# Hybrid decoder trunk on 8 cores: value projections two halves later, keys ahead of the context's end in the prologue, squares added over chunks before they are summed

## The chip, the cores and the metric

The kernel is one program that runs on the 8 NeuronCores of one Trainium2 chip (a die holds cores 0 to 3, the other 4 to 7). The cores do not talk to each other. A core has five engines with a queue of instructions each, which meet only at semaphores: TensorE (PE: matrix products and transposes), VectorE (DVE), ScalarE (ACT), GpSimd (POOL) and SyncE (SP, which here issues nearly all DMAs). The metric is the time of one execution in device microseconds on the slowest core, as a median of several runs.

## The reference, cut to what matters

One layer of a decoder trunk over 2048 tokens of width 1024, all in float32: a norm, one input projection for three groups of heads, their mixers, a norm per head, an output projection, and a gated MLP.

```python
h = rmsnorm(x, norm1_g)                       # x * rsqrt(mean(x*x) + eps) * g
proj = h @ w_in                               # 1024 -> 2*256 + 3*512 + 256 columns
y_a = chunked_sgu(gelu(a_in))                 # 4 heads: u * (W v + b) in causal chunks of 128
y_b = stick_breaking_attention(q, k, v)       # 8 heads of 64, causal
#   z = q k^T / 8; for every key s before the query t:
#   att[t, s] = sigmoid(z[t, s]) * prod over keys between s and t of sigmoid(-z)
#   y_b = att @ v
y_c = causal_pool_mixer(p_in)                 # (mean of the last 2/4/8/16 tokens - token) @ pool_w
y = rmsnorm per head of (y_a, y_b, y_c)
x = x + y @ w_o
h = rmsnorm(x, norm2_g)
x = x + (silu(g) * u) @ w_down                # g, u = causal conv of width 3 over h @ w_up
out = rmsnorm(x, final_g)
```

What the change touches is `rmsnorm(x, norm1_g)` (its sums of squares) and the projections to q, k, v and to the inputs of the other two groups.

## The kernel before

**Tiling.** Every core owns two blocks of 128 queries, with two halo tokens ahead of each for the MLP's convolution. Keys and values are needed for all 2048 tokens, so each core walks over eight tiles of 256 tokens, T = 7 down to 0 ("tiles count down"), and in each projects the tile's x to k and v and goes through the attention of its own queries on them. The order from the last key to the first is what the stick-breaking product needs: VectorE keeps it as a running product along the keys (`scan`, L1290), whose last column is carried to the next tile.

**Arithmetic.** Float32 products are made of a high and a low part of each factor: `split_products` (L187) issues three products, high·high, high·low and low·high (L192 to L194). So every x, weight, k, v and attention tile is split once: ScalarE copies the high part, VectorE or GpSimd subtracts it to get the low one. x is split on GpSimd (`low_x`, L738), the weights on VectorE (`low_w`, L1230), k on GpSimd (`low_k`, L746), v on VectorE (`low_v`, L1273).

**Prologue** (0 to 93 us). In the order of TensorE's queue (L1789 to L1870): q of the own tokens, the sums of their squares (`sum_x`, L1697: products of the squares with a two-column tile of ones, 8 chunks for each group of up to 128 tokens), the projections "p" and "u" of the own tokens, the context projection "v" for the own blocks (`project_context(0)`) and for the two blocks before them (`project_context(1)`, which reads x under the name X_PREV), then k and v of tile 7. The sums of squares are made for three x tiles here: own tokens (X_OWN), previous blocks (X_PREV) and tile 7; for the tiles after them ScalarE squares whole tokens (`square_tokens`). The mean goes through VectorE (`mean_rms`, L1244), GpSimd (`inverse_rms`, L740: power -0.5), VectorE again (`spread_rms`, L1256) and two transposes on TensorE (`turn_rms`, L1723; for the own tokens `turn_own`), after which a factor per token stands in every row. SyncE loads x in quarters into a ring of two (`load_x`, tile `x_raw`) and weights into a ring of six (`load_w`, tile `w_raw`).

**Tiles and units.** A tile has units, and TensorE's queue is a loop over all units (L1956). The first unit is the halo queries of all heads (`att_halo`); then come four pairs of heads for T of 4 and more (one query block, two heads a unit), and eight single heads for T below 4 (two query blocks). In unit n TensorE does: `scores(n)` (L1732), the attention·v product of the unit four earlier (`multiply_v`, L1770, `AV_LAG`), the transposes of the weights of the unit two earlier (`turn`, L1755, `TURN_LAG`), and one or two half jobs of projection (`project`, L1678) for the next tile. Between scores and transposes ScalarE makes two sigmoids, VectorE the scan, and GpSimd multiplies both (`weigh`, L764); after the transposes ScalarE and VectorE split the attention (`high_att`, `low_att`), and after `multiply_v` VectorE adds into `y_sb` (`add_y`).

**Jobs.** A tile has four jobs of projection: K0 and K1 (four heads each) and V for its first and second block of 128 tokens; each has two halves. `half_jobs(n)` (L103) is the table that says which halves unit n does: in a tile of five units 0, 1 | 2, 3 | 4, 5 | 6 | 7, so K0 of the next tile in unit 0, K1 in unit 1, V in units 2 to 4. The two PSUM banks `proj` take turns. The same table sets what the other engines do in the unit behind the one in which a job ends (`job_before`): VectorE scales K (`scale_k`, L1264, into `k_tmp`), ScalarE copies the high part, GpSimd subtracts the low one, and SyncE moves the result into `k_t` by four DMAs (`move_k`). There is one `k_tmp`, so K1 is scaled only when K0's four moves have landed (L1269); `scores` wait until both have (L1735):

```python
            def scale_k(J):
                ...
                if e:
                    dve.wait_ge(k_moved, 64 * e)
```

**Memory.** Tiles of the prologue lie over one another: the own tokens' x and its squares over the K weights (L259), the up weights over the V weights.

## Time and profile before

| what | value |
|---|---|
| median of 3 runs | 612.22 us (611.7 to 613.38) |
| the profiled execution | 612.44 us, its span 610.7 us |
| TensorE (PE) busy | 576.2 us, 94% of the span |
| VectorE (DVE) busy | 374.5 us, 61% |
| ScalarE (ACT) busy | 317.0 us, 52% |
| GpSimd (POOL) busy | 312.7 us, 51% |
| spans of the 8 cores | 604.9 to 610.7 us |

The profile is of the slowest core in one execution. The share of an engine is an average over parts with different limits, so the table of stretches further down cuts the span at the first scores of tiles: the prologue ends at 93.4 us, tile 7 at 130.2, the tiles after it follow by about 30.6 us each, the tiles of nine units by 36 to 42 us, and the last tile ends at about 361 us. What follows (norm per head, output projection, MLP) is the same in both kernels.

### The profile page before, as it was taken

To read this page: it belongs to the slowest core of one execution; us is meant where nothing else is said; L and a number is where in the kernel's file an instruction comes from. 1 tells how busy PE (TensorE), PEld (TensorE's weight loads), DVE (VectorE), ACT (ScalarE), POOL (GpSimd) and SP (SyncE) were. 2 spreads that over 40 slices of the span, in tenths; PEclk is the share of its full clock that TensorE was granted. 3 is DMA by queue.
4 is the path that set the end of the run, shared out by engine and by line. 5 is a ranking of instruction groups with operands and counts; after the bars stand their busy time and mean duration, and the time that the engine had idled before them with its cause. 6 is when DMAs were issued, how large, how long until landed. Compare 5 with 4: busy or idle time off the path is not lost.

```text
span 610.7 us, 11406 instructions; the slowest of 8 cores (604.9 to 610.7 us)
## 1 busy us (share of the span) xinstructions
PE 576.2 (94%) x4276; PEld 547.6 (90%) x4276; DVE 374.5 (61%) x648; ACT 317.0 (52%) x594; POOL 312.7 (51%) x335
## 2 busy tenths in 40 slices
PE   6999986999999997999999899998999999999995
PEld 6999976899999987899998788998899999999994
DVE  3664463384646467776756996576666676654442
ACT  5654347345445544556544774463766666544440
POOL 3237342564545455556454557473988888700000
PEclk9997899799999999999999995999999999999998
DMA  7839735533333332403212313363586656126601
GB/s 174 249 89 234 216 78 146 147 104 103 105 105 104 104 105 84 124 18 94 64 41 65 138 35 105 110 240 134 193 275 231 217 173 226 77 71 196 195 16 69
DMA packets 37191, 80.22 MB, mean 131 GB/s; under 512 B 6800, under 2 KB 15376, under 8 KB 37008
## 3 DMA queue, kind: packets, MB, share of 16 engines
q1 hardware_dynamic: 37136, 79.49, 44.2%
q8 instruction: 34, 0.56, 0.4%
q14 instruction: 21, 0.17, 0.1%
HBM read 68.45 MB, written 1.05 MB: 114 GB/s over the span
## 4 chain that ended last, share of the span: by engine, by line
PE 57%; issue 15%; POOL 11%; ACT 6%; DVE 5%; DMA 4%; SPq 1%; POOLq 0%; DVEq 0%; ACTq 0%
PE proj L192 8%; PE proj L194 7%; PE proj L193 7%; POOL gate L772 6%; PE turned L192 6%; PE turned L193 6%; PE turned L194 6%; PE z L192 3%; PE z L194 3%; PE z L193 3%; PE misc L1711 2%; PE z L1752 1%; DVE x_lo L1576 1%; PE z L1746 1%; PE turned L1765 1%
## 5 line engine op out<-in xcount | busy, mean ns | idle before, releaser
L890 POOL TENSOR_TENSOR up_lo<-up_raw,up_hi 128x1024 fp32r<-128x1024 f32 x28 | 68.2, 2442 | 20.6 <-ACT up_hi L1156 20.4
L192 PE MATMUL proj<-x_hi,wk_hi 128*128 128x256 f32 x256 | 76.1, 297 | 1.7 <-POOL x_lo L738 1.7
L193 PE MATMUL proj<-x_lo,wk_hi 128*128 128x256 f32 x256 | 74.1, 289 | 0.0
L194 PE MATMUL proj<-x_hi,wk_lo 128*128 128x256 f32 x256 | 74.0, 289 | 0.0
L738 POOL TENSOR_TENSOR x_lo<-x_raw,x_hi 128x512 fp32r<-128x512 f32 x36 | 47.5, 1325 | 32.5 <-ACT x_hi L937 32.5
L772 POOL TENSOR_TENSOR gate<-keep,gate 128x512 f32<-128x512 f32 (+1 forms) x56 | 63.0, 1124 | 0.0
L989 ACT ACTIVATE gate<-z 128x512 f32<-128x512 f32 (+1 forms) x56 | 31.6, 564 | 60.0 <-PE z L1746 49.0
L1307 DVE TENSOR_TENSOR_SCAN keep<-z,keep,here 128x256 f32<-128x256 f32 x64 | 46.0, 739 | 21.0 <-ACT z L990 20.9
L750 POOL TENSOR_TENSOR k_tmp<-k_tmp 128x512 fp32r<-128x512 f32 x16 | 20.6, 1290 | 64.2 <-ACT k_tmp L965 64.2
L192 PEld LDWEIGHTS proj<-x_hi,wk_hi 128*128 128x128 f32 x256 | 50.7, 198 | 2.1 <-issue 1.9
L193 PEld LDWEIGHTS proj<-x_lo,wk_hi 128*128 128x128 f32 x256 | 50.8, 199 | 0.0
L194 PEld LDWEIGHTS proj<-x_hi,wk_lo 128*128 128x128 f32 x256 | 50.7, 198 | 0.0
L193 PE MATMUL turned<-g_lo,wd_hi 128*128 128x256 f32 x176 | 49.5, 281 | 0.0
L194 PE MATMUL turned<-g_hi,wd_lo 128*128 128x256 f32 x176 | 49.5, 281 | 0.0
L192 PE MATMUL turned<-g_hi,wd_hi 128*128 128x256 f32 x176 | 49.5, 281 | 0.0
L192 PE MATMUL proj<-wv_hi,x_hi 128*128 128x512 f32 x112 | 46.0, 411 | 0.0
L768 POOL COPY carry<-keep 128x2 f32<-128x2 f32 (+1 forms) x56 | 11.5, 205 | 65.0 <-DVE keep L1305 35.7
L1314 DVE TENSOR_TENSOR att<-turned,att 128x512 fp32r<-128x512 f32 x48 | 32.3, 674 | 19.7 <-ACT att L1000 19.7
L194 PE MATMUL proj<-wv_hi,x_lo 128*128 128x512 f32 x112 | 43.9, 392 | 0.0
L193 PE MATMUL proj<-wv_lo,x_hi 128*128 128x512 f32 x112 | 43.7, 390 | 0.0
L192 PE MATMUL z<-x_hi,up_hi 128*128 128x260 f32 x128 | 36.5, 285 | 1.8 <-POOL up_lo L890 1.5
L1341 DVE TENSOR_TENSOR y_sb<-y_sb,y_acc 128x260 f32<-128x260 f32 x56 | 23.2, 414 | 21.9 <-PE y_acc L1784 13.6
(312 smaller groups left out, 1929.5 us busy)
## 6 DMA issues: line engine op xcount, KB each, us to landing
up_raw<-in_w_up SPq DMA_DIRECT2D x30, 512.0 KB, 4.7
wd_raw<-in_w_down SPq DMA_DIRECT2D x16, 704.0 KB, 5.9
w_raw<-in_w_first SPq DMA_DIRECT2D x36, 256.0 KB, 4.8
x_raw<-in_x_tiles SPq DMA_DIRECT2D x32, 256.0 KB, 2.9
k_t<-k_tmp SPq DMA_DIRECT2D x64, 128.0 KB, 2.4
x_tok<-in_x_tokens SPq DMA_DIRECT2D x14, 512.0 KB, 3.7
up_raw_more<-in_w_up SPq DMA_DIRECT2D x14, 512.0 KB, 4.9
wo_raw<-in_w_o SPq DMA_DIRECT2D x8, 512.0 KB, 4.0
```

The source lines that it names most:

```text
L192: pe.matmul(out, sh, mh, start=first and i == 0, stop=False)
L193: pe.matmul(out, sh, ml, start=False, stop=False)
L194: mm = pe.matmul(out, sl, mh, start=False, stop=last and i == n - 1)
L738: pool.tensor_tensor(x_low(X)[:, ks, 0:w], x_raw(X, q), x_high(X)[:, ks, 0:w].bitcast(F32), ALU.subtract).then_inc(xlo_done, 1)
L750: pool.tensor_tensor(low.bitcast(F32R), low, m["k_tmp"][:, 0], ALU.subtract).then_inc(k_split, 1)
L772: pool.tensor_tensor(g, m["keep"][0:r, n % RING, 0:w, 1:TW + 1], g, ALU.mult).then_inc(weighted, 1)
L890: pool.tensor_tensor(m["up_lo"][:, i % 4], up_raw(i).rearrange("p (k f) -> p k f", k=KD), m["up_hi"][:, i % 4].bitcast(F32), ALU.subtract) ...
L989: act.activation(m["gate"][0:r, n % RING, 0:w], zz, ACT.Sigmoid).then_inc(gate_done, 1)
L1307: s = dve.tensor_tensor_scan(back, first, start[:, ::-1], before, ALU.mult, ALU.add)
L1314: dve.tensor_tensor(att_columns(r, 1, own), turned[r % 2][:].rearrange("p (c t) -> p c t", t=P), att_columns(r, 0, own).bitcast(F32), ALU. ...
L1341: dve.tensor_tensor(y_h, y_h, y_acc[:, 0:TOK], ALU.add).then_inc(y_added, 1)
L1711: mm = pe.matmul(misc[0:w, cols], sq[:, k, t0:t0 + w], ones[:], start=k == 0, stop=k == KD - 1)
```

## The change

- **Jobs two halves later.** `half_jobs` counts from a start that lies 6 halves behind (`BEHIND`): unit 0 of a tile does the present tile's second V job, unit 1 the next tile's K0, unit 2 its K1, units 3 and 4 its first V job. With nine units the second V job stands in units 0 and 1, K0 in 2 and 3, K1 in 4 and 5, V in 6 and 7. The prologue projects only the first V job of tile 7, and tile 0 gets a V job in its first two units.
- **Prologue order.** K of tile 7 (`project_first`) stands ahead of the previous blocks' context; x of tile 7 is loaded ahead of X_PREV, the V weights behind it. The weights "up" and the own tokens' x change places in memory.
- **Squares.** GpSimd (`fold_own`, `fold_last`) adds the own tokens' squares over the eight chunks, VectorE (`fold_squares`) those of tile 7 and X_PREV; `sum_x` then has one product for each group instead of eight.
- **GpSimd.** The window sums of the pooling mixer (`add_windows`, `subtract_token`) move from the prologue into units 0 and 1 of tile 7. `weigh` stands on GpSimd for all units, as before.
- **Smaller.** x quarters (`x_quarters`) are split one unit later (two with nine units) and loaded accordingly; where a unit has one half job and two `multiply_v`, the half is cut in two with the second `multiply_v` in the middle.

VectorE in tile 5, in the order of its queue (line, operation, output, inputs, shape); `keep` is the scan, `k_tmp` the scaling of K, `att` and `att_halo` the splits of attention, `v_t` that of V, `y_sb` the sums of the output. Before:

```order
L1307 SCALAR_TENSOR_TENSOR keep<-z,keep,here 128x256 x2
L1270 TENSOR_TENSOR k_tmp<-proj,rstd_bc 128x512
L1314 TENSOR_TENSOR att<-turned,att 128x4x128
L1341 TENSOR_TENSOR y_sb<-y_sb,y_acc 128x260 x2
L1307 SCALAR_TENSOR_TENSOR keep<-z,keep,here 128x256 x2
L1270 TENSOR_TENSOR k_tmp<-proj,rstd_bc 128x512
L1317 TENSOR_TENSOR att_halo<-turned,att_halo 128x64
L1341 TENSOR_TENSOR y_sb<-y_sb,y_acc 128x260
L1254 TENSOR_SCALAR meansq<-tok_mean 128x2
L1341 TENSOR_TENSOR y_sb<-y_sb,y_acc 128x260
L1307 SCALAR_TENSOR_TENSOR keep<-z,keep,here 128x256 x2
L1276 SCALAR_TENSOR_TENSOR v_t<-proj,rcol,v_t 128x8x64
```

The same stretch of VectorE's queue after the change:

```order
L1352 SCALAR_TENSOR_TENSOR keep<-z,keep,here 128x256 x2
L1321 SCALAR_TENSOR_TENSOR v_t<-proj,rcol,v_t 128x8x64
L1359 TENSOR_TENSOR att<-turned,att 128x4x128
L1386 TENSOR_TENSOR y_sb<-y_sb,y_acc 128x260 x2
L1352 SCALAR_TENSOR_TENSOR keep<-z,keep,here 128x256 x2
L1315 TENSOR_TENSOR k_tmp<-proj,rstd_bc 128x512
L1362 TENSOR_TENSOR att_halo<-turned,att_halo 128x64
L1386 TENSOR_TENSOR y_sb<-y_sb,y_acc 128x260
L1299 TENSOR_SCALAR meansq<-tok_mean 128x2
L1386 TENSOR_TENSOR y_sb<-y_sb,y_acc 128x260
L1352 SCALAR_TENSOR_TENSOR keep<-z,keep,here 128x256 x2
L1315 TENSOR_TENSOR k_tmp<-proj,rstd_bc 128x512
```

The first `k_tmp` (K0) stood behind the scans of the first pair of heads and stands behind those of the second; the second one (K1) moved from behind the second pair's scans to behind the third pair's, and a split of V took K0's old place.

GpSimd in the first units of tile 7; `gate<-keep,gate` is the weighing (32 rows: the halo unit), `keep<-carry` and `carry<-keep` bring and fetch the running product, `sum` and `window` are the window sums. Before:

```order
L772 TENSOR_TENSOR gate<-keep,gate 32x256
L762 COPY keep<-carry 128x2
L738 TENSOR_TENSOR x_lo<-x_raw,x_hi 128x512
L744 TENSOR_TENSOR rcol<-meansq,minus_half 128x2
L750 TENSOR_TENSOR k_tmp<-k_tmp 128x512
L768 COPY carry<-keep 128x2
L772 TENSOR_TENSOR gate<-keep,gate 128x512
```

And after the change:

```order
L807 TENSOR_TENSOR gate<-keep,gate 32x256
L797 COPY keep<-carry 128x2
L779 TENSOR_TENSOR rcol<-meansq,minus_half 128x2
L834 TENSOR_TENSOR sum<-p_t 128x2x291
L834 TENSOR_TENSOR window<-p_t 64x260
L834 TENSOR_TENSOR window<-sum 64x260
L834 TENSOR_TENSOR sum<-sum 128x289
L834 TENSOR_TENSOR window<-sum 64x260
L834 TENSOR_TENSOR sum<-sum 64x285
L834 TENSOR_TENSOR window<-sum 64x260
L803 COPY carry<-keep 128x2
L807 TENSOR_TENSOR gate<-keep,gate 128x512
```

Seven window operations now stand between the weighing of the halo unit and that of the first pair of heads, where an x quarter and K's split stood.

SyncE in the prologue, from the loads ahead of the context's end; `x_raw` takes quarters of x (`in_x_prev`: X_PREV, `in_x_tiles`: tile 7), `w_raw` weights, `q_t` is the move of q. Before:

```order
L565 DMA x_raw<-in_x_prev 128x512 x2
L576 DMA w_raw<-in_w_first 128x512 x2
L565 DMA x_raw<-in_x_prev 128x512 x2
L576 DMA w_raw<-in_w_first 128x512 x2
L605 DMA inv_count<-in_inv_count 128x520
L565 DMA x_raw<-in_x_tiles 128x512 x2
L612 DMA q_t<-q_t 64x4x520 x2
L576 DMA w_raw<-in_w_first 128x512 x4
L565 DMA x_raw<-in_x_tiles 128x512 x2
L576 DMA w_raw<-in_w_first 128x512 x12
```

And after the change:

```order
L580 DMA x_raw<-in_x_tiles 128x512 x2
L591 DMA w_raw<-in_w_first 128x512 x2
L580 DMA x_raw<-in_x_tiles 128x512 x2
L591 DMA w_raw<-in_w_first 128x512 x2
L620 DMA inv_count<-in_inv_count 128x520
L591 DMA w_raw<-in_w_first 128x512 x4
L627 DMA q_t<-q_t 64x4x520 x2
L628 DMA query_at<-in_query_at 128x16
L591 DMA w_raw<-in_w_first 128x512 x4
L580 DMA x_raw<-in_x_prev 128x512 x2
L591 DMA w_raw<-in_w_first 128x512 x2
L580 DMA x_raw<-in_x_prev 128x512 x2
```

The quarters of tile 7 took the place of those of X_PREV, and these now stand behind all eight K weights.

The diff, cut to its core:

```diff
+BEHIND = 6
...
+SQ_TILES = (X_OWN, NT - 1, X_PREV)
...
-    if not T:
+    if T is None:
         return []
-    some = [[0, 1], [2, 3], [4, 5], [6], [7]][s] if T >= HALF else [s] if s < 8 else []
-    return [(4 * (NT - T) + a // 2, a % 2) for a in some]
+    behind = [[0, 1], [2, 3], [4, 5], [6], [7]][s] if T >= HALF else [s] if s < 8 else []
+    return [divmod(8 * (NT - 1 - T) + BEHIND + i, 2) for i in behind if T or i < 8 - BEHIND]
+
+
+def x_quarters(n):
+
+    T, s = step_in_tile(n)
+    if T is None or T < 2:
+        return []
+    q = s - (1 if T >= HALF else 2)
+    return [(T - 2, q)] if 0 <= q < XQ else []
...
+def place_of(X):
+
+    return {X_OWN: 0, NT - 1: 1, X_PREV: 2}.get(X, X_OWN - X)
...
+            def fold_own(q):
+
+                sq = m["xo_sq"]
+                pool.wait_ge(xsq_done, q + 1)
+                if q > 1:
+                    pool.wait_ge(sq_folded, q - 1)
+                pool.tensor_tensor(sq[:, 0:KQ], sq[:, 0:KQ], sq[:, q * KQ:(q + 1) * KQ], ALU.add).then_inc(sq_folded, 1)
+
+            def fold_last():
+
+                sq = m["xo_sq"]
+                pool.wait_ge(sq_folded, XQ - 1)
+                pool.tensor_tensor(sq[:, 0], sq[:, 0], sq[:, 1], ALU.add).then_inc(sq_folded, 1)
...
                 low_x(X_OWN, q)
-            pool.memset(m["q_halo"][:].bitcast(F32), 0.0).then_inc(q_halo_zero, 1)
+                if q:
+                    fold_own(q)
+            fold_last()
...
-                low_x(X_PREV, q)
+                low_x(NT - 1, q)
+            inverse_rms(NT - 1)
+            low_x(X_PREV, 0)
+            low_x(X_PREV, 1)
+            low_k(0)
+            low_x(X_PREV, 2)
+            low_x(X_PREV, 3)
+            inverse_rms(X_PREV)
+            low_k(1)
             for q in range(XQ):
-                low_x(NT - 1, q)
-                if q == 1:
-                    add_windows()
-                    subtract_token()
-                    inverse_rms(X_PREV)
-            inverse_rms(NT - 1)
...
                 if n == 0:
                     inverse_rms(NT - 2)
+                    add_windows()
+                if n == 1:
+                    subtract_token()
...
                 if w == W_K:
+                    act.wait_ge(extra_done, NUP)
+                if w == W_V:
                     act.wait_ge(extra_done, NUP + 1)
...
                 high_w(w)
+            for q in range(XQ):
+                high_x(X_PREV, q)
+                square_x(X_PREV, q)
...
+            def fold_squares(X):
+
+                sq, base = x_squares(X), XQ * place_of(X)
+                dve.wait_ge(xsq_done, base + XQ)
+                for q in range(1, XQ):
+                    if q > 1:
+                        dve.wait_ge(sq_folded, base + q - 1)
+                    dve.tensor_tensor(sq[:, 0:KQ], sq[:, 0:KQ], sq[:, q * KQ:(q + 1) * KQ], ALU.add).then_inc(sq_folded, 1)
+                dve.wait_ge(sq_folded, base + XQ - 1)
+                dve.tensor_tensor(sq[:, 0], sq[:, 0], sq[:, 1], ALU.add).then_inc(sq_folded, 1)
...
+            low_q(0)
+            low_q(1)
+            fold_squares(NT - 1)
             take("u", 1)
+            low_w(W_K)
+            low_w(W_K + 1)
+            mean_rms(NT - 1)
+            low_w(W_K + 2)
+            spread_rms(NT - 1)
+            low_w(W_K + 3)
+            take("v", 0)
...
+                src = m["q_t"][:, :, a].rearrange("p h (b t) -> p h b t", b=NBLK)[:, :, :, 0:HALO]
+                dve.tensor_copy(dst, src.bitcast(F32)).then_inc(q_halo_ready, 1)
+            mark_queries(NT - 1)
+            scale_k(0)
+            fold_squares(X_PREV)
+            for w in range(W_V, W_V + 4):
+                low_w(w)
             mean_rms(X_PREV)
-            for w in range(W_K, W_K + 4):
...
-            def project(J, half):
...
                     mm = split_products(pe, proj[J % 2][:, half * TW:(half + 1) * TW],
-                                        [(m["wk_hi"][:, k, cs], m["wk_lo"][:, k, cs], xh[:, k], xl[:, k]) for k in range(KD)])
+                                        [(m["wk_hi"][:, k, cs], m["wk_lo"][:, k, cs], xh[:, k], xl[:, k]) for k in range(start, stop)],
+                                        first=start == 0, last=stop == KD)
...
+                        pe.wait_ge(w_split, W_V + (half + 1) * kh)
                     mm = split_products(pe, proj[J % 2][:], [(xh[:, k, ts], xl[:, k, ts], m["wv_hi"][:, k], m["wv_lo"][:, k])
-                                                             for k in range(half * kh, (half + 1) * kh)], first=half == 0, last=half == 1)
-                if half == 1:
+                                                             for k in range(half * kh + start // 2, half * kh + stop // 2)],
+                                        first=half == start == 0, last=half == 1 and stop == KD)
+                if half == 1 and stop == KD:
...
-                pe.wait_ge(xsq_done, XQ * (i + 1))
+                pe.wait_ge(sq_folded, XQ * (i + 1))
...
                 for cols, w, t0 in groups:
-                    for k in range(KD):
-                        mm = pe.matmul(misc[0:w, cols], sq[:, k, t0:t0 + w], ones[:], start=k == 0, stop=k == KD - 1)
+                    mm = pe.matmul(misc[0:w, cols], sq[:, 0, t0:t0 + w], ones[:], start=True, stop=True)
...
-                        pe.wait_ge(xlo_done, XQ + k // KQ + 1)
+                        pe.wait_ge(xlo_done, 2 * XQ + k // KQ + 1)
+                    elif k == 5:
+                        sum_x(NT - 1)
...
             project_context(0)
+            xh, xl = x_high(NT - 1), x_low(NT - 1)
+
+            def project_first(ks, pairs):
+                for k in ks:
+                    pe.wait_ge(w_split, W_K + k + 1)
+                    pe.wait_ge(xlo_done, XQ + k // KQ + 1)
+                    for j in pairs:
+                        if k == 0 and j % 2 == 0:
...
+                        mm = split_products(pe, job_bank(j // 2)[:, j % 2 * TW:(j % 2 + 1) * TW],
+                                            [(m["wk_hi"][:, k, cs], m["wk_lo"][:, k, cs], xh[:, k], xl[:, k])],
+                                            first=k == j % 2 == 0, last=k == KD - 1 and j % 2 == 1)
...
+            project_first(range(0, 3), range(0, 4))
+            turn_rms(NT - 1)
+            project_first(range(3, 4), range(0, 4))
+            project_first(range(4, KD), range(0, 2))
+            project_first(range(4, KD), range(2, 4))
             sum_x(X_PREV)
             project_context(1)
-
...
+            project(2, 0)
+            project(2, 1)
...
                 halves = half_jobs(n)
+                if len(halves) == len(sums) - 1 == 1:
+                    project(*halves[0], 0, KD // 2)
+                    multiply_v(sums[1])
+                    project(*halves[0], KD // 2, KD)
+                    halves, sums = [], sums[:1]
```

## Rows read from the trace of the kernel before

**Rows 1.** stretches: us, length, busy PE, PEld, DVE, ACT, POOL, clock, DMA, GB/s.
```profile
23.40:93.40 70.00, 67.11 (x472) 63.78 (x471) 38.53 (x60) 30.77 (x53) 31.05 (x27) 0.88 0.63 162
93.40:130.20 36.80, 30.57 (x189) 27.77 (x188) 16.58 (x22) 21.82 (x39) 20.36 (x24) 0.91 0.50 138
160.90:191.50 30.60, 30.60 (x213) 28.21 (x212) 17.85 (x31) 14.70 (x33) 15.00 (x22) 1.00 0.38 104
222.20:264.00 41.80, 37.19 (x262) 34.17 (x261) 30.60 (x58) 20.19 (x47) 21.20 (x34) 1.00 0.35 95
264.00:300.20 36.20, 36.20 (x264) 33.88 (x262) 25.13 (x43) 21.09 (x50) 20.75 (x34) 1.00 0.27 74
300.20:336.10 35.90, 35.90 (x260) 33.57 (x259) 23.84 (x41) 16.68 (x40) 17.41 (x31) 1.00 0.21 45
336.10:361.10 25.00, 22.11 (x185) 20.47 (x183) 24.51 (x45) 19.61 (x46) 12.72 (x26) 1.00 0.23 85
```

**Rows 2.** timeline of TensorE (start, us, line, operation): products of squares.
```profile
23.40 4.51 PE L1711 MATMUL misc<-ones,xo_sq 128*128 128x2 f32 x64
...
64.78 3.63 PE L1711 MATMUL misc<-ones,xk_sq 128*128 128x2 f32 x32
```

**Rows 3.** stretches: behind the three groups of squares; tile 0's first units.
```profile
28.20:31.50 3.30, 3.30 (x16) 3.30 (x15) 2.69 (x3) 1.67 (x4) 3.25 (x4) 0.50 0.38 145
52.10:58.80 6.70, 6.70 (x33) 6.70 (x33) 1.56 (x3) 2.16 (x4) 6.15 (x8) 0.50 1.00 235
69.20:72.50 3.30, 3.30 (x18) 3.30 (x17) 1.02 (x3) 0.00 (x0) 0.62 (x1) 0.50 0.88 219
336.10:342.20 6.10, 4.48 (x40) 4.19 (x38) 5.85 (x10) 4.00 (x11) 1.85 (x5) 1.00 0.84 315
```

**Rows 4.** timeline of TensorE, tile 5: scores of units 1 to 3; V products.
```profile
169.68 0.64 PE L1746 MATMUL z<-k_t,q_t 128*128 128x256 f32 x4
...
176.83 0.63 PE L1746 MATMUL z<-k_t,q_t 128*128 128x256 f32 x4
...
180.96 0.39 PE L192 MATMUL proj<-wv_hi,x_hi 128*128 128x512 f32 x1
...
183.70 0.64 PE L1746 MATMUL z<-k_t,q_t 128*128 128x256 f32 x4
```

**Rows 5.** timeline, VectorE and SyncE, tile 5: K scaled, moved; last, landings of k_t.
```profile
172.78 0.66 DVE L1270 TENSOR_TENSOR k_tmp<-proj,rstd_bc 128x512 f32<-128x512 f32 x1
...
180.11 0.69 DVE L1270 TENSOR_TENSOR k_tmp<-proj,rstd_bc 128x512 f32<-128x512 f32 x1
...
182.86 2.51 SPq L591 DMA_DIRECT2D k_t<-k_tmp  x4
...
DMA to landing us min/median/max: 2.4/2.4/2.5
```

**Rows 6.** timeline of VectorE: the own tokens' factors spread.
```profile
30.10 2.60 DVE L1261 COPY spread<-front_stat 18x256 f32<-18x256 f32 x1 [0.61 <-POOL rcol L744]
```

**Rows 7.** timeline of VectorE: four weight splits without and beside window sums on GpSimd.
```profile
20.85 2.73 DVE L1241 SCALAR_TENSOR_TENSOR wup_lo<-w_raw,g,wup_hi 128x512 fp32r<-128x512 f32 x4
...
57.40 4.77 DVE L1241 SCALAR_TENSOR_TENSOR wk_lo<-w_raw,g,wk_hi 128x512 fp32r<-128x512 f32 x4 [3.19 <-ACT wk_hi L927]
```

**Rows 8.** page, part 6: DMA issues, count, KB each, us to landing.
```profile
w_raw<-in_w_first SPq DMA_DIRECT2D x36, 256.0 KB, 4.8
x_raw<-in_x_tiles SPq DMA_DIRECT2D x32, 256.0 KB, 2.9
```

**Rows 9.** timeline of GpSimd: first and last rows of window sums and token subtraction.
```profile
51.84 1.15 POOL L799 TENSOR_TENSOR sum<-p_t 128x582 f32<-128x582 f32 x1
...
59.39 2.23 POOL L808 TENSOR_TENSOR p_t<-window,p_t 128x260 f32<-128x260 f32 x2
```

**Rows 10.** waits of TensorE in tile 3: for whom, us, times.
```profile
PE y_acc L1781 <- DVE y_sb L1341: 3.6, 3, 1.5
```

**Rows 11.** timeline of TensorE, tile 1: scores of unit 6.
```profile
326.53 0.64 PE L1746 MATMUL z<-k_t,q_t 128*128 128x256 f32 x4
```

209 lines of the change are left out of this document (82 added, 127 removed).

## The prediction

> **What bounds the kernel now.** I read the table of stretches first, one stretch per part of the program [rows 1]. The reader is to see that TensorE (column PE) is the busy engine nearly everywhere: 30.60 of 30.60 us in the tile that begins at 160.9 (the tiles at 130.2 and 191.5 read the same), 36.20 of 36.20 in the one at 264.0. There only less TensorE work, a faster clock, or nothing can help, and any new wait costs its full length. The places with slack are the prologue (23.4 to 93.4: busy 67.11 of 70.00, but at a mean granted clock of 0.88), the first tile (93.4 to 130.2: busy 30.57 of 36.80), tile 3 (222.2 to 264.0: busy 37.19 of 41.80) and the last tile (22.11 of 25.00). After 361.1 nothing is edited. Tiles count down, tile 7 first.
>
> Second, what the prologue spends at a slow clock: three groups of two-column products that add up squares [rows 2] take 4.51, 4.51 (the second, at 49.5, reads as the first) and 3.63 us, and behind each the granted clock stands at 0.50, that is 1.2 GHz, for 3.3, 6.7 and 3.3 us [rows 3]. Third, the way of a K projection from PSUM to the tile that reads it [rows 4, 5], since the change moves it.
>
> **Prologue.** The 64 products of the squares become 8 (four for the own tokens, two each for two tiles), as VectorE or GpSimd first adds the eight chunks. From [rows 2] one of 128 rows costs about 4.5/16 to 3.63/16 = 0.23 us, so 12.6 us become about 1.4: minus 11.2. Without them the clock has no cause to fall behind them: half of 13.3 us, minus 6.7. The second V job of tile 7 leaves for tile 7's first unit: 24 products of 512 columns at 0.23 (twelve of them fill the 2.74 us from 180.96 to the scores at 183.70 [rows 4]), minus 5.5. If nothing new waited, the first scores would come at 93.4 - 23.4 = 70.
>
> New waits take much of it back. (a) The own tokens' factors are spread by a VectorE copy of 2.60 us and a small one [rows 6]; they ended at about 32.9 and now end near 32.3, since weights that still land late hold the means, and TensorE, now 4 us early, needs them at 31.0: 1.3. (b) The squares of tile 7 are folded behind the q copies and q split; three adds of 0.7 and one of 0.4 (the price of VectorE's split of the same size [rows 7]) make 2.5 us, and the product meant to be hidden in the context's middle waits about 2.2 for it. (c) The previous block's x now loads behind all eight K weights. Its two pairs of quarters go through a ring of two: load (about 4.8, [rows 8]), split about 2, load again 4.8, square 0.6, folds 2.5, some 14.5 us, beside which TensorE has only the 8 us or so of K that are left: 6. (d) After an idle stretch that long I expect the half clock once more, as in [rows 3]: 3.4. (e) The first scores wait for K1's landing: its high copy now stands on ScalarE behind two x copies of tile 6 that may start only when the context is done, and the 7 us chain of [rows 5] from there has the one V job of 5.5 beside it: 2.3. (f) Small ones (first u product, K weights): 1.6. Sum 16.8. The first scores come 23.4 - 16.8 = 6.6 us earlier, near 86.8. Ends: 70, where no wait binds, and 93.4, where they eat all.
>
> The Trainium skill ("SBUF — State Buffer", section "Who interferes with whom") says that a VectorE instruction with two SBUF inputs and a GpSimd one that reads SBUF shut each other out for a whole instruction. The trace agrees: four splits took 2.73 us with GpSimd idle and 4.77 beside the window sums [rows 7]. The rule speaks against the folds, which have two SBUF inputs beside GpSimd's x splits: by it each of two folds on the path could lose one GpSimd instruction more, 2 x 1.15 us by [rows 9], and the sum would be 630. I keep the sum without it.
>
> **Tile 7.** It gains 5.5 us of TensorE work, and GpSimd's window sums and token subtraction move here: nine instructions from 51.84 to 61.62 [rows 9], 9.5 us, which stand between the weighing of units 0, 1 and 2, for which the transposes wait. In the prologue they cost nothing. K of tile 6 also comes one unit later. Against that are 6.2 us of idle time and a half clock at its start (mean 0.91). I take 7 us longer; ends 2 (idle time takes most of it) and 13. Tile 6 then starts 0.4 us later than before: what the prologue gains is gone.
>
> **Tiles 6, 5 and 4: the new wait.** V's second half of the present tile now stands in unit 0, K0 of the next tile in unit 1, K1 in unit 2. Before, it was K0 in unit 0, K1 in unit 1. The trace of tile 5 gives the clockwork, from its start at 160.9 [rows 1, 4]: scores of units 1, 2, 3 at 8.8, 15.9, 22.8, next tile at 30.6, where the stretch ends. VectorE scales K0 at 172.78, 3.1 us after the scores of unit 1; K0 goes through ScalarE and GpSimd, SyncE issues four moves, and K1, in the same buffer, is scaled at 180.11, just as K0 has landed [rows 5]: 7.3 us. K1's four moves are issued from 182.86 in 2.51 us, the last so at about 184.8, and land 2.4 to 2.5 us later, at 187.25: 7.15 us after its scaling, 4.2 before the next scores. One unit later, K0 is scaled at 15.9 + 3.1 = 19.0, K1 at 26.3, and lands at 33.5. The next tile's halo scores, ready to start at 30.6, need all of K and are next in TensorE's queue: they wait 3.0 us. Queued behind the scaling are VectorE's splits of attention, behind the high copy ScalarE's; those have slack inside the unit. Three tiles: 9.1 us. An idle stretch of 3 us can bring the half clock, as in [rows 3], at a price of about 1.7 for each 3.3 us; I charge two of the four boundaries, tile 7's among them: 3.4. Ends: 0 (K lands in time) and 9.1 + 3 x 3.4.
>
> **Tile 3.** Its K moves later too, but its units are more. The edit that cuts a projection in two and puts the second head's product in the middle covers the waits for y_sb, 3.6 us in three waits [rows 10]. At this tile's end K1 lands about when it is needed; I leave 1.1 for it: minus 2.5. Ends -4.6 and 0.
>
> **Tiles 2 and 1.** K1 is scaled in unit 6 instead of 4, where its own scaling stood 3.1 us after the scores. Scores of unit 6 came at 326.53, 26.3 after the tile's start [rows 11]; plus 3.1 and 7.15, landing at 36.6, where tile 1 takes 35.9 and tile 2 36.2: 0.8 and 0.5, together 1.4 with the issue. Ends 0 and 4.
>
> **Tile 0.** Two V halves, 5.5 us, come into its first two units, 336.1 to 342.2, where TensorE idled 6.10 - 4.48 = 1.6 [rows 3]; a little more hides later: plus 3.5. Ends 0 and 5.5.
>
> **Others.** GpSimd weighs all units before and after; x quarters, pads and loads move by a unit or more with slack, at nothing: what hides them is TensorE's full tile, and if that cover goes, each is one GpSimd instruction (1.15 us for the nearest in size [rows 9]) late. The x quarters may not move earlier, since V now reads the old x one unit longer.
>
> **Sum.** -6.6 + 7 + 9.1 + 3.4 - 2.5 + 1.4 + 3.5 = +15.3. The profiled execution took 612.44 (span 610.7 and 1.7 around it), 0.2 above the median of 612.22. So 612.4 + 15.3 = 627.7, forecast 628.
>
> **Rivals.**
> 1. K lands in time (faster). If tiles 6 to 1 show no wait at their ends, the terms 9.1, 3.4, 1.4 and 1.1 and some 4 of tile 7's go: 628 - 19 = 609, down to 600 if the prologue's waits are short too. It decides from 3.0 us of the K chain, at DVE's scaling of K1. For it: before, K1 had 4.2 us to spare, and units that run longer move the next scores. Against: the two scalings are bound by one buffer, and one unit of 6.9 us is more than 4.2 us.
> 2. The idle ends of tiles cost the clock each time. Four boundaries with two half stretches each, and tile 7 longer by 4: 636. For it: after the middle group of squares 6.7 us stood at half [rows 3]. Against: 3 us is a short stretch, and the waits of 1.5 us in tile 3 left the clock at 1.00 [rows 1].
> 3. The prologue gives more. If x arrives without wait and the clock stays up, (c), (d) and (e) shrink from 11.7 to about 2: 618. For it: loads land in 2.9 to 4.8 us [rows 8]. Against: the ring of two.
> 4. All cancels, within 0.3%, where waits of tiles shrink by half and the prologue gives 8 more: 612.
>
> **Chances.** Forecast (620 to 632) 0.48; rival 2 (632 to 640) 0.20; rival 3 (614 to 620) 0.17; rival 4 0.05; rival 1 0.10. A measurement of this kernel can't tell less than 0.3%, some 1.8 us, from no change. So faster 0.10, same 0.05, slower 0.85. The range that should hold 8 of 10 is 613 to 637; the likeliest case's own is 620 to 632.
>
> **What would show it.** In the profile after: eight products of squares and a clock at 1.00 behind the first of them; the first scores between 80 and 93; TensorE idle about 3 us just before the halo scores of tiles 5, 4 and 3, ended by the moves of k_t; distances of those halo scores of 33.6 us or more; tile 3 with no waits for y_sb. Wrong would be: distances still near 30.6, or first scores before 78, or tile 7 no longer than 37.

## The result, and the profile after

The changed kernel takes 631.3 us (median; 630.33 to 631.79) against 612.2 us of the kernel before on the same chip (611.7 to 613.38): a ratio of 1.0306, 95% interval 1.0281 to 1.0331. It is slower by some 19 us; 628 was forecast, with a range of 613 to 637. Its profiled execution took 630.9 us against 612.44, 18.5 us more; the span of its slowest core (core 3) is 629.2 us. In some executions, whatever the kernel, the cores show a lower granted clock and take longer (the kernel before took 662.72 us once here, and 631.1 and 629.0 us in the median of two later batches), so the runs below are compared by their ratio to the kernel before in the same batch, where one is given, and by the stretches ahead of the output.

Where the time went is read from the starts of the halo scores, which cut the span as in [rows 1], and from the first product of the output (the "joins", in which the heads in `y_sb` are put together). The table has, for each stretch, the median over the eight cores, and for the profiled cores (core 1 before, core 3 after) the single number; the prediction's term stands beside them.

| stretch | before: median, core 1 | after: median, core 3 | moved by (median; core 3 to core 1) | predicted |
|---|---|---|---|---|
| first scores at | 92.5, 93.4 | 87.2, 91.7 | -5.3; -1.7 | -6.6 |
| tile 7 | 35.8, 36.8 | 41.3, 41.3 | +5.5; +4.5 | +7 |
| tiles 6, 5, 4 together | 91.9, 91.9 | 103.4, 103.4 | +11.4; +11.4 | +9.1 and +3.4 for the clock |
| tile 3 | 41.9, 41.9 | 39.8, 40.6 | -2.1; -1.3 | -2.5 |
| tiles 2 and 1 | 72.1, 72.1 | 75.7, 75.7 | +3.6; +3.6 | +1.4 |
| tile 0 | 25.0, 25.0 | 28.4, 29.9 | +3.4; +4.9 | +3.5 |
| output joins begin at | 359.4, 361.1 | 377.3, 382.5 | +17.9; +21.4 | +15.3 |

What follows the joins is not edited: 249.6 us on core 1 before, 246.7 on core 3 after.

The table of stretches of the kernel after, core 3, columns as in [rows 1], for the prologue, tiles 7, 5, 3, 1 and 0:

```profile
23.00:91.70 68.70, 50.36 (x343) 47.76 (x342) 40.03 (x71) 30.86 (x53) 20.83 (x17) 0.88 0.62 163
91.70:132.95 41.25, 31.52 (x189) 28.00 (x189) 17.89 (x25) 21.63 (x39) 29.12 (x36) 0.89 0.46 125
168.40:203.10 34.70, 32.34 (x212) 29.16 (x212) 18.15 (x31) 14.49 (x32) 14.85 (x23) 0.95 0.36 91
236.30:276.90 40.60, 38.58 (x262) 35.23 (x262) 29.25 (x57) 21.88 (x50) 20.70 (x33) 0.96 0.35 93
314.70:352.60 37.90, 36.02 (x258) 33.50 (x258) 24.26 (x43) 16.66 (x40) 17.67 (x33) 1.00 0.21 48
352.60:382.50 29.90, 28.66 (x206) 25.67 (x206) 23.70 (x43) 18.43 (x42) 12.54 (x25) 0.94 0.19 71
```

Tile 5 held 30.60 us of TensorE work in 30.60 us [rows 1]. The same number of instructions (212 against 213) now takes 32.34 us in 34.70: 2.4 us of idle time, and 1.7 more because the mean granted clock is 0.95. The prologue lost 67.11 - 50.36 = 17 us of TensorE work and its first scores come only 1.7 us earlier on the profiled core: the rest became idle time.

The idle time of the tiles stands in one place. Timeline of TensorE of the kernel after: start, duration, and in brackets how long the engine had been idle before and what ended it; the halo scores of tiles 6, 5, 4 and 2:

```profile
132.95 3.62 PE L1801 MATMUL z<-k_t,q_halo 128*32 128x256 f32 x16 [4.38 <-DMA k_t<-k_tmp]
168.39 3.56 PE L1801 MATMUL z<-k_t,q_halo 128*32 128x256 f32 x16 [2.54 <-DMA k_t<-k_tmp]
...
203.11 2.06 PE L1801 MATMUL z<-k_t,q_halo 128*32 128x256 f32 x16 [2.37 <-DMA k_t<-k_tmp]
...
276.94 2.07 PE L1801 MATMUL z<-k_t,q_halo 128*32 128x256 f32 x16 [1.75 <-DMA k_t<-k_tmp]
```

Every tile from 6 to 0 begins with a wait for the moves of K, 16.7 us in seven waits on this core; before there was none. The sixteen products after the wait show the clock: 2.06 us at full clock, 3.6 at 1.2 GHz.

The way of K in tile 5, to be read beside [rows 5] (VectorE's two scalings and SyncE's moves of K1):

```profile
188.69 0.67 DVE L1315 TENSOR_TENSOR k_tmp<-proj,rstd_bc 128x512 f32<-128x512 f32 x1
...
195.90 0.69 DVE L1315 TENSOR_TENSOR k_tmp<-proj,rstd_bc 128x512 f32<-128x512 f32 x1
...
198.66 2.51 SPq L606 DMA_DIRECT2D k_t<-k_tmp  x4
```

From scaling K0 to scaling K1 7.21 us pass (7.33 before), from scaling K1 to the halo scores at 203.11 another 7.21 (7.15 before). The chain is as long as it was; it begins 20.3 us into the tile (188.69 - 168.39) instead of 11.9 (172.78 - 160.91). Of these 8.4 us, 7.1 are the unit; the other 1.3 were lost at the tile's start, where the clock was half (the scores of unit 2 come 17.2 us into the tile instead of 15.9).

### The profile page after: what moved, and what is told of

The parts are those of the page before. It is cut to its first block, busy times and chain, and to the rows that moved or that the text cites. A ratio compares the mean times of both kernels' runs of the same rounds, so it can differ in the third digit from the quotient of the medians.

```text
span 629.2 us, 11203 instructions; the slowest of 8 cores (620.0 to 629.2 us)
## 1 busy us (share of the span) xinstructions
PE 570.7 (91%) x4164; PEld 538.1 (86%) x4164; DVE 378.5 (60%) x656; ACT 315.8 (50%) x594; POOL 316.9 (50%) x339
## 4 chain that ended last, share of the span: by engine, by line
PE 39%; issue 22%; POOL 19%; DMA 7%; DVE 5%; ACT 5%; SPq 2%; POOLq 0%; DVEq 0%; ACTq 0%
POOL gate L807 8%; PE turned L207 6%; PE turned L208 6%; PE turned L209 6%; POOL x_lo L759 4%; PE proj L207 3%; PE proj L208 3%; PE proj L209 3%; PE z L207 3%; PE z L208 2%; PE z L209 2%; DMA w_raw<-in_w_first 2%; PE z L1801 1%; DMA x_raw<-in_x_tiles 1%; SPq L606 1%
## 5 line engine op out<-in xcount | busy, mean ns | idle before, releaser
L1030 ACT ACTIVATE gate<-z 128x512 f32<-128x512 f32 (+1 forms) x56 | 31.6, 563 | 84.8 <-PE z L1795 52.9
L207 PE MATMUL proj<-wv_hi,x_hi 128*128 128x512 f32 x128 | 53.1, 415 | 0.0
L209 PE MATMUL proj<-wv_hi,x_lo 128*128 128x512 f32 x128 | 50.7, 396 | 0.0
L208 PE MATMUL proj<-wv_lo,x_hi 128*128 128x512 f32 x128 | 50.5, 395 | 0.0
L1359 DVE TENSOR_TENSOR att<-turned,att 128x512 fp32r<-128x512 f32 x48 | 32.5, 678 | 28.5 <-ACT att L1041 28.3
L1386 DVE TENSOR_TENSOR y_sb<-y_sb,y_acc 128x260 f32<-128x260 f32 x56 | 23.4, 418 | 39.3 <-PE y_acc L1833 20.3
L1801 PE MATMUL z<-k_t,q_halo 128*32 128x256 f32 x128 | 22.4, 345 | 19.8 <-DMA k_t<-k_tmp 16.7
```

Of the source, the lines that this page charges most:

```text
L207: pe.matmul(out, sh, mh, start=first and i == 0, stop=False)
L208: pe.matmul(out, sh, ml, start=False, stop=False)
L209: mm = pe.matmul(out, sl, mh, start=False, stop=last and i == n - 1)
L1030: act.activation(m["gate"][0:r, n % RING, 0:w], zz, ACT.Sigmoid).then_inc(gate_done, 1)
L1359: dve.tensor_tensor(att_columns(r, 1, own), turned[r % 2][:].rearrange("p (c t) -> p c t", t=P), att_columns(r, 0, own).bitcast(F32), ALU. ...
L1386: dve.tensor_tensor(y_h, y_h, y_acc[:, 0:TOK], ALU.add).then_inc(y_added, 1)
```

## The experiments

For the first four runs below there is no interval of the ratio; their argument rests on the stretches. Medians over eight cores, us:

| run | first scores | 7 | 6 | 5 | 4 | 3 | 2 | 1 | 0 | joins at |
|---|---|---|---|---|---|---|---|---|---|---|
| before | 92.5 | 35.8 | 30.7 | 30.6 | 30.7 | 41.9 | 36.2 | 35.9 | 25.0 | 359.4 |
| after | 87.2 | 41.3 | 35.1 | 34.7 | 34.0 | 39.8 | 37.9 | 37.8 | 28.4 | 377.3 |
| scale_first | 88.5 | 41.3 | 33.4 | 31.1 | 31.1 | 37.1 | 36.2 | 35.9 | 28.4 | 363.2 |
| k_back | 90.6 | 35.1 | 32.2 | 30.7 | 30.7 | 37.3 | 36.2 | 35.9 | 25.0 | 355.1 |
| windows_back | 88.6 | 34.9 | 35.5 | 34.8 | 34.6 | 39.2 | 38.0 | 37.6 | 28.4 | 372.8 |
| unfolded | 92.9 | 40.8 | 35.6 | 34.7 | 34.6 | 39.1 | 36.6 | 38.0 | 29.2 | 381.7 |
| keep_late | 86.5 | 41.1 | 35.5 | 34.7 | 34.7 | 39.8 | 37.9 | 37.6 | 28.3 | 374.6 |
| prev_early | 83.2 | 41.5 | 35.3 | 34.7 | 34.0 | 39.9 | 37.9 | 37.8 | 28.3 | 373.1 |
| folds_only | 88.3 | 36.1 | 30.7 | 30.6 | 30.7 | 41.9 | 36.2 | 35.9 | 25.0 | 355.7 |
| split_only | 93.5 | 35.9 | 30.7 | 30.6 | 30.7 | 37.3 | 36.2 | 35.9 | 25.0 | 355.6 |
| folds_split_first | 89.2 | 36.4 | 30.7 | 30.6 | 30.7 | 37.0 | 36.2 | 35.9 | 25.0 | 351.6 |
| best_again | 88.1 | 37.6 | 31.0 | 30.6 | 30.7 | 37.0 | 36.2 | 35.9 | 25.0 | 352.5 |
| all_repaired | 92.0 | 33.9 | 31.5 | 30.7 | 30.7 | 37.0 | 36.2 | 35.9 | 25.0 | 352.8 |

Two theories stood against each other. The first: the shift of the half jobs makes K late, so each tile waits, and the other edits are worth something by themselves. The second: the longer tiles come from the other edits (x quarters, window sums on GpSimd, longer queues on VectorE), and the shift is harmless or even good.

### K scaled first in VectorE's unit (scale_first)

```diff
                 sums = sums_of(n - AV_LAG) if n >= AV_LAG else []
+                J = job_before(n)
+                if J is not None and k_job(J):
+                    scale_k(J)
                 if sums:
                     add_y(sums[0])
                 if n < NU:
                     scan(n)
...
-                J = job_before(n)
-                if J is not None:
-                    if k_job(J):
-                        scale_k(J)
-                    else:
-                        low_v(J)
+                if J is not None and not k_job(J):
+                    low_v(J)
```

> The changed kernel with one edit: VectorE scales K as the first instruction of its unit, ahead of the sum into y_sb and the scans (3.1 us earlier in the unit), everything else as changed. Theory A (the K chain of scaling, copy, split, move and landing, twice through one buffer, sets the start of the next tile): both scalings come 2 to 3 us earlier, the waits of the halo scores for k_t (2.4 to 2.5 us at tiles 5, 4 and 3, 1.3 to 1.9 at 2, 1 and 0) fall below 0.5 us each, with the half clock behind them, and the time is 612 to 618 us instead of 631.3. Rival B (the four moves and what stands ahead of them in SyncE's queue set the landing, not the scaling): the waits stay above 2 us, 628 to 632 us. Rival C (a scan that starts 0.7 us later costs every unit as much as the wait costs a tile): waits gone but units longer, 625 to 635 us.

The joins begin at 363.2 instead of 377.3, 14.1 us earlier; the time is 631.9 us against 631.1 of the kernel before in the same batch, a ratio of about 1.00 where the changed kernel had 1.0306. Tiles 5 and 4 take 31.1 us, tiles 2 and 1 what they took before the change. The halo scores of tiles 5, 4 and 3 (core 2), with the waits at the ends of tiles 6, 5 and 4:

```profile
161.94 2.06 PE L1800 MATMUL z<-k_t,q_halo 128*32 128x256 f32 x16 [0.37 <-DMA k_t<-k_tmp]
...
193.06 2.06 PE L1800 MATMUL z<-k_t,q_halo 128*32 128x256 f32 x16 [0.29 <-DMA k_t<-k_tmp]
...
224.14 2.03 PE L1800 MATMUL z<-k_t,q_halo 128*32 128x256 f32 x16 [0.28 <-DMA k_t<-k_tmp]
```

The waits are 0.3 to 0.4 us and the clock is full behind them. Theory A holds with its numbers for tiles 6 to 1; the wait at tile 7's end (3.3 to 4.7 us over the cores) stays. The timeline of VectorE in tile 5 shows the second thing that binds the chain, the scaling of K0 and of K1:

```profile
177.83 0.69 DVE L1315 TENSOR_TENSOR k_tmp<-proj,rstd_bc 128x512 f32<-128x512 f32 x1 [1.06 <-PE proj L209]
...
185.85 0.69 DVE L1315 TENSOR_TENSOR k_tmp<-proj,rstd_bc 128x512 f32<-128x512 f32 x1 [3.25 <-DMA k_t<-k_tmp]
```

K0 is now scaled the moment its products end. K1 is not: VectorE stands idle 3.25 us until K0's four moves have left the one buffer. In the changed kernel the end of the scans and that landing came within 0.1 us of each other (195.90), so that the trace alone didn't say which one bound.

### The half jobs back in their old units (k_back)

```diff
-BEHIND = 6
+BEHIND = 8
...
-            project(2, 0)
-            project(2, 1)
+            for J in (2, 3):
+                project(J, 0)
+                project(J, 1)
```

with the copy and split of the second V job back in the prologue, and tile 6's factors turned and copied in unit 1 again instead of 2.

> The changed kernel with the half jobs back in their old units (K of the next tile in units 0 and 1, V behind it; the second V job of tile 7 back in the prologue, tile 0 without projection), all other edits kept. Theory A (the shift by two halves causes the tile ends' waits, 4 us or more of tile 7 and 5 us of tile 0): tiles 6, 5, 4 take 30.7 us again, tile 0 takes 25.0, the first scores come 3 to 5 us later than in the changed kernel, and the time is 604 to 610 us. Rival B (other edits make the tiles long, such as the x quarters one unit later or the projection cut in two): tiles 6 to 4 stay above 32.5 us and the time above 620.

Joins at 355.1: 22.2 us ahead of the changed kernel and 4.3 ahead of the kernel before; 625.4 us beside 631.1. Tiles 5 and 4 take 30.7 us, tile 0 25.0. One stretch each of core 6 (tiles 5 and 0):

```profile
161.20:191.90 30.70, 30.70 (x213) 28.26 (x212) 17.94 (x31) 14.77 (x32) 14.91 (x23) 1.00 0.37 102
...
332.10:357.00 24.90, 22.01 (x185) 20.38 (x182) 24.41 (x45) 19.52 (x45) 12.72 (x26) 1.00 0.23 86
```

TensorE is busy 30.70 of 30.70 again. The x quarters still come a unit later, the half projections are still cut, the window sums still stand in tile 7: none of these lengthens tiles 5 to 0. The second theory falls for these. Tile 6 was expected at 30.7 too and took 32.2 in the median (31.6 to 34.5): on every core TensorE waits there for a split of x on GpSimd, 0.7 to 2.1 us, which it does not do in this tile of the kernel before. The x quarters a unit later are the likely cause, though no run takes them back alone; all_repaired, with the window sums back in the prologue, still shows up to 1.0 us of this wait. The first scores came 3.4 us later (the V job is back), and tile 7 took 35.1 in spite of the window sums, which the next run must explain.

### The window sums back in the prologue (windows_back)

```diff
             inverse_rms(NT - 1)
+            add_windows()
+            subtract_token()
             low_x(X_PREV, 0)
...
                     inverse_rms(NT - 2)
-                    add_windows()
-                if n == 1:
-                    subtract_token()
```

> The changed kernel with GpSimd's window sums and token subtraction back in the prologue (ahead of the previous blocks' x splits, where GpSimd idles some 10 us). Theory A (they stand between the weighings of units 0 to 2, which the transposes wait for): tile 7 takes 37 to 39 us instead of 41.3 and the time is 626 to 629 us. Rival B (tile 7's end waits for K of tile 6, which has its own clock, so that what is saved in its first units is lost at its end): tile 7 stays above 40.5 us and the time within 630 to 632.

Tile 7 takes 34.9 us, 6.4 less and 2 less than the 37 to 39 expected, and the joins come 4.5 us earlier (640.4 us against 631.1 of the kernel before in the same batch, 1.5% more). Theory A holds. Waits of TensorE in tile 7, the changed kernel first and then this one, core 1 of both (who waits, for whom, us, times, longest):

```profile
PE z L1801 <- DMA k_t<-k_tmp: 4.4, 1, 4.4
...
PE turned L1814 <- POOL gate L807: 2.6, 1, 2.6
```

```profile
PE z L1800 <- DMA k_t<-k_tmp: 3.0, 1, 3.0
```

The wait of the transposes for GpSimd's weighing is gone. What GpSimd does there in the changed kernel: the first and last of the seven window operations, the subtraction of the token, and the weighings of the first and second pair of heads (core 3).

```profile
106.02 1.16 POOL L834 TENSOR_TENSOR sum<-p_t 128x582 f32<-128x582 f32 x1
...
110.82 0.74 POOL L834 TENSOR_TENSOR window<-sum 64x260 f32<-64x260 f32 x1
...
111.76 1.18 POOL L807 TENSOR_TENSOR gate<-keep,gate 128x512 f32<-128x512 f32 x1
...
115.68 1.45 POOL L843 TENSOR_TENSOR p_t<-window,p_t 128x260 f32<-128x260 f32 x2
...
122.34 1.17 POOL L807 TENSOR_TENSOR gate<-keep,gate 128x512 f32<-128x512 f32 x1
```

It is not the first pair's weighing that is late: its transposes start at 117.14 without a wait. GpSimd works without a pause of note from 106.0 to 125.5, and in this row the second pair's weighing ends only at 123.5, when TensorE's transposes have waited 2.60 us (1.7 to 4.1 over the cores):

```profile
123.56 0.77 PE L1814 MATMUL turned<-ident,gate 128*128 128x128 f32 x4 [2.60 <-POOL gate L807]
```

From 123.50 to 126.90 the granted clock is 0.57 on average; in windows_back, where the transposes do not wait, it is 1.00 behind them (core 1, 118.00 to 121.40). On core 1 the 6.4 us are above all this wait (2.6), the half clock behind it, and 1.4 us less of the wait for K. In k_back the same additions hold up no transposes: the second pair is weighed from 123.36 to 124.55, and its transposes come at 126.01. TensorE has one long wait in tile 7 there (core 6):

```profile
PE misc L1780 <- DVE spread L1308: 4.1, 1, 4.1
```

It is the wait for tile 6's factors, 4.5 us in the kernel before too, and with it TensorE comes to the transposes later. Tile 7 takes 35.1 us with the window sums in k_back and 33.9 without them in all_repaired, which differs in more: the 6.4 us belong to the window sums and the shifted jobs together.

### Without the folds (unfolded)

```diff
                 for cols, w, t0 in groups:
-                    mm = pe.matmul(misc[0:w, cols], sq[:, 0, t0:t0 + w], ones[:], start=True, stop=True)
+                    for k in range(KD):
+                        mm = pe.matmul(misc[0:w, cols], sq[:, k, t0:t0 + w], ones[:], start=k == 0, stop=k == KD - 1)
```

and no `fold_own`, `fold_last` and `fold_squares`.

> The changed kernel without the folds: eight two-column products for each group of tokens again (64, 32 and 32 product records instead of 8, 4 and 4), no additions of squares on GpSimd or VectorE. Theory A (the folds take 11 us of products and some half clock off TensorE and cost waits of about 4.2 us at tile 7's squares and part of 9.7 us at the previous blocks'): first scores 4 to 8 us later than in the changed kernel, 634 to 640 us. Rival B (what the folds save comes back as the waits for them): first scores within 2 us, 629 to 633 us.

First scores 5.7 us later (92.9), joins 4.4 later; 652.0 us against 631.1 of the kernel before in the same batch. The products of squares, core 3, timeline of TensorE:

```profile
23.28 5.40 PE L1756 MATMUL misc<-ones,xo_sq 128*128 128x2 f32 x64
...
73.17 6.96 PE L1756 MATMUL misc<-ones,xp_sq 128*128 128x2 f32 x32 [2.96 <-ACT xp_sq L980]
```

Theory A holds: the wait for the previous blocks' squares is 2.96 us where the folds make it 9.7, but the products cost 6.96 at the low clock. The folds' net is about 5 us in this order, not the 11.2 of the products and not nothing. One difference stays open: tile 2 took 36.6 us here, 1.3 less than in the changed kernel. K1's four moves were issued at the same point of the tile (from 24.1 us for K0's first) and landed in 2.4 to 2.5 us, where one of the changed kernel's four took 3.6; why it did was not found.

### Two edits on the previous blocks' x (keep_late, prev_early)

The longest wait of the changed kernel's prologue, core 3:

```profile
PE misc L1760 <- DVE xp_sq L1287: 9.7, 1, 9.7
PE misc L1760 <- DVE xk_sq L1287: 4.2, 1, 4.2
...
PE z L1801 <- issue: 3.2, 1, 3.2
```

keep_late moves one instruction of ScalarE, `keep_rms(NT - 1)`, behind the last four K weights and two quarters of x:

```diff
-            keep_rms(NT - 1)
             for w in range(W_K + 4, W_V):
                 high_w(w)
             for q in range(XQ):
                 high_x(X_PREV, q)
                 square_x(X_PREV, q)
+                if q == 1:
+                    keep_rms(NT - 1)
```

> The changed kernel with one edit on ScalarE: the copy of tile 7's factors, for which it waits 11.4 us in its queue, stands behind the last four K weights and the first two quarters of the previous blocks' x. Theory A (this wait in ScalarE's order, not the ring of two alone, made the previous blocks' x late, so that TensorE waited 9.7 us for its squares): that wait falls to 2 to 5 us, first scores 4 to 7 us earlier than in the changed kernel (80 to 86 us by core instead of 85 to 92). Rival B (the loads through the ring of two set it): the wait stays above 8 us and the first scores within 2 us.

First scores 0.7 us earlier in the median, ratio 1.0248 (95% interval 1.0213 to 1.0284); the wait is still 7.4 us on core 3, 4.7 to 8.4 over the cores:

```profile
PE misc L1761 <- DVE xp_sq L1288: 7.4, 1, 7.4
```

A miss for theory A: ScalarE, freed of that wait, now idles 7.5 us for a K weight that SyncE loads only behind q's move (core 3), and takes the previous blocks' x at 58.98 instead of 59.39:

```profile
54.90 0.72 ACT L968 ACTIVATE wk_hi<-w_raw,g 128x512 fp32r<-128x512 f32 x1 [7.54 <-DMA w_raw<-in_w_first]
```

prev_early moves the first two loads of that x ahead of q's move, and their copies and squares ahead of these weights:

```diff
+            load_x(X_PREV, 0)
+            load_x(X_PREV, 1)
             sp.wait_ge(q_split, 2)
...
-            keep_rms(NT - 1)
-            for w in range(W_K + 4, W_V):
-                high_w(w)
-            for q in range(XQ):
+            for q in range(2):
                 high_x(X_PREV, q)
                 square_x(X_PREV, q)
+            for w in range(W_K + 4, W_V):
+                high_w(w)
+            for q in range(2, XQ):
+                high_x(X_PREV, q)
+                square_x(X_PREV, q)
+            keep_rms(NT - 1)
```

> The changed kernel with the first two quarters of the previous blocks' x loaded ahead of q's move on SyncE (for which that queue waits until about 44 us), and copied and squared ahead of the last four K weights on ScalarE, whose wait for tile 7's factors stands behind all of them. Theory A (the previous blocks' x is late because of what it is queued behind on these two engines): TensorE's wait for its squares falls from 8.0 to 9.7 us to below 4, first scores 4 to 8 us earlier than in the changed kernel (78 to 86 us by core), all later tiles as there. Rival B (the loads are then bound by the weights in the same transfers, so the wait only changes its name, to a K weight): first scores within 2 us of the changed kernel.

```profile
PE misc L1766 <- DVE xp_sq L1293: 3.8, 1, 3.8
```

The wait falls from 9.7 to 3.8 us on core 3 (2.3 to 5.0 over the cores), and the first scores come 4.0 us earlier in the median (79.0 to 84.1 over the cores). So it was the order on SyncE and on ScalarE that made this x late, together with the ring of two; the edit moves both, and how much each is worth is not shown. The kernel as a whole stays slow (1.015, 95% interval 1.0116 to 1.0183, against the kernel before on that chip): a prologue that is 9.3 us shorter than the old one doesn't pay for tiles that each wait for K.

### The kernel before with the folds alone (folds_only)

The edit is that of the diff (`fold_own`, `fold_last`, `fold_squares`, one product a group), with `fold_squares(X_PREV)` ahead of `take("v", 0)`, the one for tile 7 within the splits of the K weights, and

```diff
-                if k == 2:
-                    sum_x(NT - 1)
                 if k == 6:
+                    sum_x(NT - 1)
+                if k == 7:
                     turn_rms(NT - 1)
```

> The kernel before with the folds alone: GpSimd adds the own tokens' squares, VectorE those of the previous blocks (ahead of the context's first half being taken) and of tile 7 (within the K weights' splits), one product for each group of tokens; the sum for tile 7 stands before K's seventh chunk instead of its third, the transposes one chunk later. Jobs, order of the prologue and window sums as before. Theory A (the folds are a gain of their own, which the shift of the jobs gives away): first scores 5 to 8 us earlier than in the kernel before (86 to 88 us), all tiles as before, so 604 to 608 us or a ratio of 0.987 to 0.993. Rival B (the waits for the folds eat the gain in this order too): first scores within 2 us of the kernel before, ratio 0.997 to 1.003.

608.1 us against 613.7: ratio 0.9907, interval 0.9881 to 0.9932. First scores 4.2 us earlier, somewhat less than the 5 to 8 expected, all tiles as before. The folds are a gain. TensorE waits for them in this order too (core 7, products of the previous blocks' squares and waits):

```profile
49.23 0.98 PE L1741 MATMUL misc<-ones,xp_sq 128*128 128x2 f32 x4 [4.46 <-DVE xp_sq L1270]
```

```profile
PE y_acc L192 <- DVE wv_lo L1258: 5.1, 1, 5.1
```

4.5 us for the fold, and 5.1 for a V weight that TensorE, now early, has to wait for: of the 11 us of products that the folds take off TensorE about 4 are left.

### The kernel before with the cut half projection alone (split_only)

```diff
                 halves = half_jobs(n)
+                if len(halves) == len(sums) - 1 == 1:
+                    project(*halves[0], 0, KD // 2)
+                    multiply_v(sums[1])
+                    project(*halves[0], KD // 2, KD)
+                    halves, sums = [], sums[:1]
                 if halves:
```

> The kernel before with the half projection cut around the second product with v, and nothing else. Theory A (it covers the three waits for y_sb in tile 3): tile 3 takes 37 to 38.5 us instead of 41.9, every other tile as before, a ratio near 0.994 (609 us). Rival B (the waits move to the next unit, or VectorE's sum is late elsewhere): tile 3 above 40 us, ratio above 0.997.

607.3 us against 613.7: ratio 0.9899, interval 0.9867 to 0.9932. Tile 3 takes 37.3 us instead of 41.9, everything else is as before. The stretch of tile 3 on core 7:

```profile
224.40:261.60 37.20, 36.96 (x262) 34.10 (x261) 28.18 (x56) 20.29 (x47) 21.40 (x34) 1.00 0.37 105
```

37.19 us busy of 41.80 [rows 1] became 36.96 of 37.20. The three waits for y_sb of [rows 10], 3.6 us, are gone, and 1.0 us besides. The total moved by 6.4 us, 1.8 more than tile 3; tile 3's 4.6 lie within the interval (4.2 to 8.2 us), and the rest is not explained.

### Kernels put together (folds_split_first, best_again, all_repaired)

folds_split_first is the kernel before with the folds, the cut half projection and K scaled first.

> The kernel before with three edits: the folds as in the run with the folds alone, the half projection cut around the second product with v, and K scaled ahead of the sum and the scans on VectorE. If the edits add up: first scores 86 to 88 us, tiles of five units 30.6, tile 3 37.3, output joins 10 to 12 us earlier than in the kernel before, ratio 0.980 to 0.984 (600 to 602 us). Rival (tiles bound by TensorE give nothing for an earlier K, and the folds' gain is lost in tile 7): ratio 0.990 or more.

Its four times are 602.6, 604.1, 644.1 and 655.4 us against 613.7, from which no interval was made; the joins come 7.8 us earlier, where 10 to 12 were expected. The same kernel again, with an interval:

> The kernel before with the folds, the cut half projection and K scaled first on VectorE, once more for a ratio with its interval: two undisturbed times of 602.6 and 604.1 us against 613.7 say 0.981 to 0.986.

Ratio 0.9813, interval 0.9786 to 0.984 (618.1 against 629.0 us on that chip). It beats the kernel before, and by that the changed one, which was not run beside it. From tile 5 on its tiles are those of split_only, with 37.0 for tile 3; K scaled first gives these nothing, as they had no wait for K. Tile 7 takes 37.6 us where split_only took 35.9: part of what the folds give at the first scores is lost there. all_repaired is the changed kernel with everything repaired (jobs and window sums back, K first, the previous blocks' x early):

> The changed kernel's prologue, folds and cut half projection, with five repairs: half jobs in their old units, window sums back in the prologue, K scaled first in VectorE's unit, and the two edits on the previous blocks' x of the run before this. If the prologue in the changed order is worth something by itself: first scores 86 to 90 us, joins 10 to 13 us earlier than in the kernel before, ratio 0.978 to 0.985. Rival (the order of the prologue is worth nothing against the old order with folds): ratio 0.985 to 0.992.

0.9853, interval 0.9812 to 0.9894. Its first scores come at 92.0, later than the 86 to 90 expected, and its joins at 352.8, those of best_again at 352.5: the new order of the prologue is worth nothing against the old order with the same folds. By the joins that is the rival's case, though the ratio stands at the border of the two.

## Why the prediction was right, and where it was not

**K one unit later.** Right in place and mechanism, and near in size. 3.0 us were predicted for each of three tiles; core 3 waits 4.38, 2.54, 2.37 and 2.38 us at the ends of tiles 7, 6, 5 and 4. scale_first takes the waits away without moving a half job, k_back with moving them. The claim that one buffer binds the two scalings was true, but the trace of before didn't show it, as VectorE's order gave the same moment; scale_first did. Tile 4, where the clock stayed full, took 33.2 us, a little less than the 33.6 that was named as the sign.

**The clock behind the waits.** Two boundaries of four were charged with 1.7 us each. Stretches of core 3 behind the halo scores' waits of tiles 6, 5 and 4:

```profile
132.95:136.40 3.45, 3.45 (x17) 2.81 (x18) 1.17 (x2) 0.00 (x0) 1.85 (x3) 0.50 0.67 233
...
168.40:171.80 3.40, 3.40 (x17) 2.75 (x18) 0.23 (x1) 0.00 (x0) 0.90 (x1) 0.51 0.81 283
203.10:206.00 2.90, 2.89 (x25) 2.76 (x26) 0.80 (x3) 0.80 (x3) 1.00 (x1) 1.00 0.89 307
```

Three of the four (tile 3's begins at the low clock as well, 3.41 us for its sixteen products) stood at 1.2 GHz for some 3.4 us, so 1.7 us each: 5.1 instead of 3.4. Tile 0's start is a fifth, and the transposes' wait in tile 7 was followed by half clock as well. After idle stretches of the same length, 2.37 and 2.38 us, the clock was full once and low once.

**Tile 7.** The size was near (+4.5 on the profiled cores, +5.5 in the median, forecast 7) and one of its reasons was wrong. "It gains 5.5 us of TensorE work" is false: unit 0 takes the second V job of tile 7, but the second V job of tile 6 leaves for tile 6. Eight half jobs stand in the tile before and after, and TensorE's records there are 189 both times. The prologue's 5.5 us go to tile 0 alone, where the sum had counted them a second time. What lengthens tile 7 is what the paragraph named besides: the window sums (windows_back: 6.4 us) and K of tile 6 (a wait of 4.38 us), against which the old wait for tile 6's factors shrinks from 4.5 to 1.2 us. A wait of 1.5 us for VectorE's split of V (`v_t`) is new and was not foreseen.

**The prologue, as a sum.** -6.6 was forecast; the median over the cores moved by -5.3, the core that ends last by -1.7 only. The terms:

- The products went as computed: those of the own tokens (four, in eight records) take 0.79 us instead of 4.51 [rows 2], and behind them the clock stays up, where it stood at 0.50 before [rows 3]:

```profile
23.84 0.79 PE L1760 MATMUL misc<-ones,xo_sq 128*128 128x2 f32 x8
```

```profile
23.80:28.00 4.20, 4.20 (x35) 4.13 (x35) 3.71 (x8) 2.35 (x4) 0.34 (x1) 1.00 0.86 180
```

- Wait (b), tile 7's squares, was put at 2.2 us and is 4.2 on core 3, 1.5 to 4.2 over the cores. Wait (c), the previous blocks' x, was put at 6 and is 9.7, 8.0 to 9.7 over the cores. This is the term that was sized too small: its load was laid behind the ring of two alone, and keep_late and prev_early show what it left out, the order of SyncE (q's move and the weights) and of ScalarE ahead of it.
- Part of (c) is the fold itself. The folds of tile 7 and those of the previous blocks on VectorE, and what GpSimd did beside the latter:

```profile
44.05 2.14 DVE L1285 TENSOR_TENSOR xk_sq<-xk_sq 128x512 f32<-128x512 f32 x3
46.23 0.42 DVE L1287 TENSOR_TENSOR xk_sq<-xk_sq 128x256 f32<-128x256 f32 x1
...
68.61 4.05 DVE L1285 TENSOR_TENSOR xp_sq<-xp_sq 128x512 f32<-128x512 f32 x3 [4.20 <-ACT xp_sq L983]
72.70 1.37 DVE L1287 TENSOR_TENSOR xp_sq<-xp_sq 128x256 f32<-128x256 f32 x1
```

```profile
69.17 1.27 POOL L785 TENSOR_TENSOR k_tmp<-k_tmp 128x512 fp32r<-128x512 f32 x1 [6.20 <-ACT k_tmp L1006]
70.40 3.38 POOL L759 TENSOR_TENSOR x_lo<-x_raw,x_hi 128x512 fp32r<-128x512 f32 x2
```

  They take 2.56 us with GpSimd idle and 5.42 beside its splits. The Trainium skill ("SBUF — State Buffer", section "Who interferes with whom") says that a VectorE instruction with two SBUF inputs contends with a GpSimd one that reads SBUF; the trace agrees, with 2.9 us more. The prediction weighed this rule and left it out of its sum: that was a step that missed, by 2.9 us at one fold of the two, where 2 x 1.15 had been the rule's price.
- (d) came: from 74.20 to 80.00 the granted clock is 0.53, and behind the squares of tile 7 (46.80 to 52.00) 0.50, which wasn't counted:

```profile
46.80:52.00 5.20, 5.20 (x24) 5.20 (x25) 3.33 (x8) 0.00 (x0) 1.14 (x1) 0.50 0.81 181
74.20:80.00 5.80, 5.79 (x28) 5.80 (x29) 5.80 (x10) 1.38 (x2) 1.14 (x1) 0.53 0.61 185
```

- (e) came by its mechanism, 3.15 us for 2.3. The profile names no releaser, but the last of K1's moves, issued at 88.5, takes 3.1 us and lands just ahead of the first scores at 91.68. ScalarE's copy of K1 stands behind two x copies that wait for the context's last product:

```profile
83.16 1.15 ACT L978 ACTIVATE x_hi<-x_raw 128x512 fp32r<-128x512 f32 x2 [4.31 <-PE turned L209]
84.21 0.62 ACT L1006 ACTIVATE k_tmp<-k_tmp 128x512 fp32r<-128x512 f32 x1
```

- (a), 1.3 us for late factors, is nothing on core 3 and 0.2 to 2.7 on others. (f), 1.6, is 1.2 on core 3: 0.8 for q's scaling and 0.4 for a K weight.

**Tile 3.** Forecast -2.5, measured -2.1 in the median, of two larger parts than thought: the cut gives 4.6 (the outer end that was named), and the late K with its clock takes 2.5 back.

**Tiles 2 and 1.** +3.6 for +1.4 (by the prediction's own figures, 36.6 against 36.2 and 35.9, it was 1.1): the same chain, undersized at its last step. K1 is scaled 29.4 us into tile 2 (306.37 - 276.94), as computed; it was to land 7.15 us later and lands after 8.3, since one of its four moves takes longer (trace of `k_t`, 306 to 316 us, issue to landing):

```profile
DMA to landing us min/median/max: 2.4/2.4/3.6
```

In tile 1 one takes 4.0 us. Here the price of the move was a row of another tile [rows 5], and nothing in the text allowed for the spread.

**Tile 0.** +3.5 was forecast; 3.4 in the median, 4.9 where the clock fell at its start.

**The total** was 3 us short of the measured one. Up to the joins the profiled cores moved by 21.4 us for 15.3, and 2.9 us came back behind the joins, where nothing was edited: that the total lay so near is in part luck. It is also luck that the terms that were too small (prologue's waits, clock, tiles 2 and 1) and one that was counted twice (5.5 us in tile 7) went against each other. Of the rivals, number 2, the clock at each boundary, lay nearest (636; two half stretches at each of four boundaries, as it says, would make some 642, and one at each 636). Number 1, K in time, is what scale_first makes. "Others" was put at nothing: in the changed kernel no wait for a split of x shows, and in k_back tile 6 waits 0.7 to 2.1 us for one, where the text had put it at 1.15 once the cover goes.

## What to carry to other kernels

A projection that leaves its engine early is not slack: count from its last product through scaling, split, move and landing to the tile that reads it, and shift it only by less than what is left (here 4.2 us were left and 7 were taken). Where a change has several edits, time each alone: two of these gave 1% each, and the one that moved the most instructions cost more than both together. Moving the consumer's own instruction to the front of its engine's queue (one line here, 14 us) comes before moving work between stages.

## What was not expected of the hardware

- A small copy on VectorE can last as long as what GpSimd does beside it: the spread of the own tokens' factors, 18 x 256, took 2.59 to 2.62 us on all eight cores before [rows 6], beside two splits of x on GpSimd of 1.27 us each. In the changed kernel it takes 1.38 or 1.39 us on the six cores where one split begins just ahead of it, and 0.27 on core 2, beside a split as well, which then lasts 1.47. On core 3 GpSimd is idle from 29.03 to 30.68:

```profile
30.11 0.28 DVE L1306 COPY spread<-front_stat 18x256 f32<-18x256 f32 x1
```

- The cores of one execution part in the prologue: first scores came within 1.7 us of each other before (91.8 to 93.5) and within 6.4 in the changed kernel (85.3 to 91.7). The tiles keep that difference only in part: cores 0 and 7, 5.9 us apart at the first scores, both begin the joins at 377.5.
